# Output projection by seven half-block products per pair of token tiles, with the sampled tokens on four groups of PE columns

## The chip, the cores and the metric

The kernel runs on one core of one Trainium2 chip. The metric is the time of one execution on the device, in microseconds (us). All data are float32. The engines are called as the profile calls them: PE (TensorE, matmuls; PEld are its weight loads), DVE (VectorE), ACT (ScalarE), POOL (GpSimd) and SP (SyncE, which here issues most DMAs).

## The reference, cut to what matters

The program is one step of a one-layer decoder on 1024 prompt tokens and 32 sampled tokens (8 sequences of 4), with a model width of 1024. The part that matters here is its end:

```python
mixed = (gate_a * jnp.einsum('bte,ed->btd', o_a, w_branch_a)
         + gate_b * jnp.einsum('bte,ed->btd', o_b, w_branch_b))
x_new = x + jnp.einsum('btd,de->bte', mixed, w_out).astype(x.dtype)
...
y_prompt = rmsnorm(hp, final_gain)
y_sample = rmsnorm(hs, final_gain)
```

`o_a` and `o_b` are the results of the two attention branches, `mixed` is 1056 x 1024 (prompt and sampled tokens together), and `w_out` is 1024 x 1024. `rmsnorm` divides each token's row by the root of its mean square and multiplies by the gain.

## The kernel before, in words

The stages run one after the other: norm, gated delta rule with its projections, K/V, prompt attention, sampled attention, merge. The change touches `stage_merge` alone (from line 2543 on). Orders are written out by hand: each engine has its own program, and semaphores join them.

**Merge pairs.** `stage_merge` goes through NP = 16 pairs of weight columns: four of branch a, four of branch b, eight of the gates (`MERGE_PAIRS`). Each pair is computed already by seven products of half blocks in place of eight (`product`, line 2679). POOL forms the sums of weight blocks (`sums`, lines 2760 to 2765), DVE and POOL the sums of activation blocks (`sources`, lines 2802 to 2805 and 2771 to 2777), and DVE adds the products up as it reads them from PSUM (line 2833). After each gate pair ACT takes tanh, and DVE's `mix(j)` (lines 2813 to 2818) makes column block j of `mixed`: two scalar_tensor_tensor of 528 elements, one of 1056 and a tensor_tensor of 1056. `mixes` counts the finished blocks, eight in all. The last, `mix(7)`, runs after the last product of the last pair.

**Output projection.** PE's `project` (line 2705) takes nine token tiles (eight of 128 prompt tokens, then one of the 32 sampled ones) in two halves of 512 output columns. For each of the 18 outputs it accumulates eight matmuls, one for each block of 128 rows of `w_out`. A float32 matmul appears in the trace as two instructions, so 18 x 8 matmuls are 288. The eight PSUM banks are used in turn; from output 8 on PE waits for the read of the output eight before it (`summed`).

**Behind the projection.** For each tile DVE adds 0.5 times the two outputs to x (line 2847, 512 elements each), ACT squares the row with its sum (line 2746), POOL takes the power -0.5 (lines 2794 and 2795), and DVE multiplies by the root and the gain (line 2853), one tile behind. SP stores the result (line 2651) and loads the next x tile into the same buffer; three x buffers lie in the weight tile `W[0]`.

**The loads of `w_out`.** SP issues them in the turn of pair 9 (lines 2642 to 2644): rows 0 to 3 go to `early`, which lies in `oBT`, rows 4 to 6 to `late`, in `TA`, and row 7 to `Wo7`.

Of the kernel before, what the change touches and what calls it, by code (L numbers as in the profile page):

```python
# [2515 lines left out]
MERGE_PAIRS = [("a", m) for m in range(KT // 2)] + [("b", m) for m in range(KT // 2)] + [("g", j) for j in range(KT)]  # L2516
HALF, QUARTER = T // 2, T // 4
# [25 lines left out]
def stage_merge(nc, g, x_prompt, x_sample, w_in, w_branches, w_out, final_gain, y_prompt, y_sample):  # L2543
# [8 lines left out]
    with ExitStack() as ctx:  # L2552
# [3 lines left out]
        def sem(name):  # L2556
# [4 lines left out]
        TA = sb("TA", [P, 3 * 4 * HALF])  # L2561
# [15 lines left out]
        x_loaded = [sem(f"x_loaded{n}") for n in range(NX)]  # L2577
        y_stored = [sem(f"y_stored{n}") for n in range(NX)]
# [3 lines left out]
        summed, squared, rooted, p_step, y_ready = (  # L2582
            sem("summed"), sem("squared"), sem("rooted"), sem("p_step"), sem("y_ready"))
        block = ctx.enter_context(nc.Block())

        def x_tile(prompt, sample, t):
            if t < PT:
                return prompt[0, t * P:(t + 1) * P, :]
            return sample.rearrange("b s n -> (b s) n")

        def rows(t):
            return P if t < PT else SAMPLE
# [41 lines left out]
        def _(sp):  # L2634
# [11 lines left out]
            for t in range(NX):  # L2646
                sp.dma_start(xt[t], x_tile(x_prompt, x_sample, t)).then_inc(x_loaded[t], 16)
            for t in range(TT):
                r = rows(t)
                sp.wait_ge(y_ready, t + 1)  # L2650
                sp.dma_start(x_tile(y_prompt, y_sample, t), xt[t % NX][0:r]).then_inc(y_stored[t % NX], 16)
                if t + NX < TT:
# [3 lines left out]
            for n in range(NX):  # L2656
                sp.wait_ge(y_stored[n], 16 * len(range(n, TT, NX)))
# [379 lines left out]
```

## Time and profile before

| what | us |
|---|---|
| median of three runs | 2071.52 |
| lowest and highest of the three | 2070.17 and 2077.94 |
| the profiled execution, its own time | 2074.22 |
| span of the profiled execution | 2072.4 |
| output projection on PE, first matmul to last | 1942.17 to 2065.90 |

The span reaches from the first to the last recorded instruction; the execution's own time holds also what lies around it. Positions in the trace are microseconds from the span's start. "Releaser" is what ended an engine's idle time. The profile's granted clock (PEclk) is 1.00 when PE has its upper level of 2.4 GHz and 0.50 at the lower one of 1.2 GHz.

### The profile page before, as it was taken

How to read it: one execution, taken by the hardware profiler on the slowest of the kernel's cores; microseconds unless marked ns; L12 is line 12 of the kernel's file. 1: busy time of each engine (PE TensorE's matmuls, PEld its weight loads, DVE VectorE, ACT ScalarE, POOL GpSimd, SP SyncE). 2: the span in 40 equal slices, each digit the busy share in tenths (PEclk: the TensorE clock that was granted, in tenths of full speed). 3: DMA queues.
4: the chain of work that ended last, by engine and by line, in shares of the span. 5: the costliest groups of instructions: out<-in, count | busy, mean ns of one | idle time of the engine just before them, and what ended most of it. 6: DMA issues, size and time to landing. Idle time of an engine off the chain costs nothing. (4 is left out here: it accounts for less than half of the span.)

```text
span 2072.4 us, 38005 instructions
## 1 busy us (share of the span) xinstructions
PE 1982.0 (96%) x16233; PEld 1413.5 (68%) x16233; DVE 955.1 (46%) x2287; ACT 584.6 (28%) x1477; POOL 240.2 (12%) x220
## 2 busy tenths in 40 slices
PE   8899999999999999999999999799888999999998
PEld 5566667676767666657777776655666888888643
DVE  4546464646465564222666667534334123333212
ACT  3324232323232333102544455423351000111000
POOL 1001010101001010100000000022223523111000
PEclk9899999999999999999999999989998999999999
DMA  5101010101111002023100000199692114111021
GB/s 147 41 12 53 22 43 22 44 23 43 31 44 31 24 12 83 18 103 101 37 12 11 11 12 1 60 325 318 257 379 104 41 30 134 41 41 41 31 81 56
DMA packets 121786, 151.37 MB, mean 73 GB/s; under 512 B 28003, under 2 KB 105227, under 8 KB 113084
## 3 DMA queue, kind: packets, MB, share of 16 engines
q1 hardware_dynamic: 110756, 76.78, 12.6%
q0 software_dynamic: 10864, 72.16, 9.6%
q8 instruction: 130, 2.13, 0.4%
q14 instruction: 36, 0.29, 0.0%
HBM read 136.83 MB, written 16.26 MB: 74 GB/s over the span
## 5 line engine op out<-in xcount | busy, mean ns | idle before, releaser
L870 PE MATMUL g_ps<-hT,W 128*128 128x352 f32 x1440 | 496.8, 474 | 0.2
L870 PEld LDWEIGHTS g_ps<-hT,W 128*128 128x128 f32 x1440 | 252.1, 192 | 101.9 <-issue 5.5
L1708 PE MATMUL p_ps<-hT,Wpair 128*128 128x352 f32 x384 | 127.7, 461 | 0.9 <-PEq L1438 0.6
L691 POOL TENSOR_TENSOR g_ss<-g_ss,g_half 128x18 f32<-128x18 f32 x8 | 25.8, 3224 | 627.8 <-DVE g_ss L1185 627.8
L2833 DVE TENSOR_TENSOR m_TA<-m_ps,m_TA 128x528 f32<-128x528 f32 x56 | 38.9, 706 | 129.0 <-PE m_ps L2679 129.0
L1158 DVE SCALAR_TENSOR_TENSOR KV<-X,taps,KV 128x1024 f32<-128x1024 f32 x72 | 92.0, 1278 | 0.8
L1855 ACT ACTIVATE p_Ps<-p_Ps,p_nmx 128x128 f32<-128x128 f32 (+7 forms) x64 | 49.7, 777 | 144.8 <-DVE p_nmx L1886 144.8
L2327 ACT COPY s_XT<-s_ps 128x512 f32<-128x512 f32 x128 | 66.5, 597 | 70.0 <-PE s_ps L2112 69.9
L1708 PEld LDWEIGHTS p_ps<-hT,Wpair 128*128 128x128 f32 x384 | 66.9, 192 | 24.6 <-issue 0.8
L1741 PE MATMUL p_ps<-slcT,W 64*128 64x256 f32 (+1 forms) x320 | 79.2, 376 | 0.8 <-ACT W L1841 0.8
L2112 PE MATMUL s_ps<-identity,s_G 128*128 128x128 f32 x512 | 66.0, 283 | 12.8 <-ACT s_XT L2327 9.7
L1886 DVE CUSTOM_DVE_ANT_0 p_Ps<-p_ps,p_ctile 128x128 f32<-128x128 f32 (+7 forms) x64 | 48.4, 756 | 55.2 <-PE p_ps L1741 55.0
L2112 PEld LDWEIGHTS s_ps<-identity,s_G 128*128 128x128 f32 x512 | 56.3, 144 | 24.8 <-ACT s_XT L2327 11.3
L1741 PEld LDWEIGHTS p_ps<-slcT,W 64*128 64x128 f32 x320 | 54.7, 186 | 24.2 <-issue 18.8
L1901 DVE COPY p_PTs<-p_ps 128x512 f32<-128x512 f32 (+3 forms) x96 | 53.5, 558 | 37.6 <-PE p_ps L1751 34.0
L1741 PE MATMUL p_ps<-winT,W 64*128 64x256 f32 (+1 forms) x288 | 69.0, 364 | 0.0
L2705 PE MATMUL m_ps<-oBT,m_mixed 128*128 128x512 f32 (+1 forms) x144 | 64.8, 592 | 0.0
L775 ACT ACTIVATE g_Ot<-g_ps,g_co 128x128 f32<-128x128 f32 x64 | 23.5, 367 | 140.8 <-PE g_ps L1073 140.8
L1317 DVE COPY g_vn<-g_ps 128x128 f32<-128x128 f32 x64 | 18.5, 289 | 97.0 <-PE g_ps L1065 74.6
L768 ACT ACTIVATE g_tok<-g_ps,g_co 128x128 f32<-128x128 f32 (+1 forms) x72 | 21.1, 367 | 138.4 <-PE g_ps L900 138.4
L2679 PE MATMUL m_ps<-hT,WS 128*128 128x264 f32 x256 | 58.9, 386 | 0.0
L2679 PE MATMUL m_ps<-hT,m_WS 128*128 128x264 f32 x256 | 58.9, 386 | 0.0
(468 smaller groups left out, 3910.6 us busy)
## 6 DMA issues: line engine op xcount, KB each, us to landing
W<-in_w_in_dram SPq DMA_DIRECT2D x32, 512.0 KB, 3.9
n_x<-in_x_prompt_dram SPq DMA_DIRECT2D x8, 512.0 KB, 7.0
g_S<-in_state_gdn_dram SPq DMA_DIRECT2D x8, 512.0 KB, 5.4
out_dram<-g_S POOLq DMA_DIRECT2D x8, 512.0 KB, 3.8
Wpair<-in_w_in_dram SPq DMA_DIRECT2D x16, 256.0 KB, 3.4
WS<-in_w_in_dram SPq DMA_DIRECT2D x8, 512.0 KB, 4.6
m_WS<-in_w_in_dram SPq DMA_DIRECT2D x8, 512.0 KB, 4.6
WS<-in_x_prompt_dram SPq DMA_DIRECT2D x8, 512.0 KB, 3.3
```

The source lines that it names most:

```text
L870: ins = pe.matmul(ps[:, k.bank, 0:w], W[:, c_, kt, :], hT[:, kt, t0:t0 + w], start=kt == 0, stop=kt == KT - 1)
L1158: v.scalar_tensor_tensor(yp, xp, scale, yp, ALU.mult, ALU.add).then_inc(y_half if j == CONV - 1 else y_tap, 1)
L1708: ins = pe.matmul(ps[:, fill_bank(n), 0:w], W[:, "qz".index(x), kt, :], hT[:, kt, t0:t0 + w], start=kt == 0, stop=kt == KT - 1)
L1741: ins = pe.matmul(out, q, k, start=True, stop=True)
L1855: act.activation(Ps[m % 2][:, 0:w], Ps[m % 2][:, 0:w], ACT.Exp, scale=-1.0, bias=nmx[:, m % 2, 1:2], accum_out=rs[:, qt % 2, 1, gr:gr + 1] ...
L1886: v.tensor_tensor_reduce(Ps[m % 2][:, 0:w], s_slc[:, 0:w], c["causal"][:, SEQ - w:SEQ], 1.0, BIG, ALU.add, ALU.min, nmx[:, m % 2, 1:2]).th ...
L1901: v.tensor_copy(PTs[gr][:, ts[0]:ts[-1] + 1, :].rearrange("p t q -> p (t q)"), sT[:, 0:len(ts) * P]).then_inc(s_free, 1)
L2112: ins = pe.transpose(ps[:, k.bank, j * P:(j + 1) * P], G[half][:, (4 * q + j) * P:(4 * q + j + 1) * P], g.ident)
L2327: act.copy(to.rearrange("p j n -> p (j n)"), ps[:, k.bank, :]).then_inc(x_emptied, 1)
L2679: ins = pe.matmul(bank[:, q, :], A[:, slot, kt, :], src[:, kt, q * QUARTER:(q + 1) * QUARTER], start=kt == 0, stop=kt == n - 1)
L2705: ins = pe.matmul(ps[0:r, n % 8, :], mixed[:, kt, t * P:t * P + r], Wo[kt][:, h * 512:(h + 1) * 512], start=kt == 0, stop=kt == KT - 1)
L2833: v.tensor_tensor(to, banks(p, k), of, ALU.add).then_inc(dve_read, 1)
```

## The change

The prompt tokens are taken as four pairs of token tiles (p and p + 4), the rows of `w_out` as two halves of four blocks, its columns as two halves of 512: a 2 x 2 block product, done by seven products in place of eight for each pair. Left operands are `MA11`, `MA12`, `MA22` and the sums `SB1` to `SB4`; right operands are `B11`, `B21`, `B22` and the sums `TB1` to `TB4`. Each product (`out`) is one bank of 128 x 512, accumulated over four row blocks. The order on PE is: p1 for all four pairs, the sampled tokens, p2 for all four pairs, then p6, p7, p5, p4, p3 for each pair.

- The four `SB` sums are tensor_tensor of 4 x 512 elements for all pairs at once, on DVE, after `mix(7)`. The four `TB` sums have the same size and run on POOL after the last product of the merge pairs. PE waits for all four `SB` and two `TB` before the first p6, for the third `TB` before p7 and the fourth before p4.
- ACT copies p1 to `u1` with a factor of 0.5. POOL adds `u1` to x, and later `u2` and `u3`; DVE forms `u2` from p6 and `u3` from p7 and reads p5 twice, p4 and p3 once.
- The 32 sampled tokens take four groups of 32 PE columns: group q computes output columns 256q to 256q + 255 and writes partitions 32q to 32q + 31 of one bank, so 32 matmuls of 128x32 by 128x256. Their row of squares is summed over the groups by a matmul with a constant (`fold`) of one column.
- Every x tile has a buffer of its own (in `oAT`, for the sampled ones in `W[0]`), and is loaded as soon as `mix(t)` has freed it. The sampled tile is loaded and stored by four DMAs. Four loads of `fold` and four of `gain_q` are added behind those of `w_out`; `late` now holds rows 4 to 7.
- The last result is that of tile 3, 128 rows; before it was the sampled tile, 32 rows.

```diff
-        TA = sb("TA", [P, 3 * 4 * HALF])
+        TA = sb("TA", [P, 5 * HALF + 4 * D])
...
-        Wo7 = sb("Wo7", [P, D])
+        gain_q, fold = sb("gain_q", [P, QCOLS]), sb("fold", [P, P])
...
-        late = TA[:, 5 * HALF:5 * HALF + 3 * D].rearrange("p (k n) -> p k n", k=3)
+        late = TA[:, 5 * HALF:5 * HALF + 4 * D].rearrange("p (k n) -> p k n", k=4)
         early = oBT[:].rearrange("p r t -> p (r t)")[:, 0:4 * D].rearrange("p (k n) -> p k n", k=4)
-        Wo = [early[:, kt, :] for kt in range(4)] + [late[:, kt, :] for kt in range(3)] + [Wo7[:]]
-        NX = 3
-        xt = [W[0][:].rearrange("p s k n -> p (s k n)")[:, n * D:(n + 1) * D] for n in range(NX)]
-        junk = hT[:, 0, 0:D]
+        B11, B12, B21, B22 = (w[:, :, h * 512:(h + 1) * 512] for w in (early, late) for h in range(2))
+        TB = TH[:].rearrange("p s k n -> p (s k n)")[:, 0:3 * 2048].rearrange("p (s k n) -> p s k n", s=3, k=4)
+        w_flat = [w[:].rearrange("p s k n -> p (s k n)") for w in W]
+        TB1, TB2, TB4 = (TB[:, n] for n in range(3))
+        TB3 = w_flat[0][:, 0:2048].rearrange("p (k n) -> p k n", k=4)
+        h_flat = hT[:].rearrange("p k t -> p (k t)")
+        SB1, SB2, SB4 = (h_flat[:, n * 2048:(n + 1) * 2048].rearrange("p (k n) -> p k n", k=4) for n in range(3))
+        MA11, MA12, MA21, MA22 = (mixed[:, 4 * k:4 * k + 4, 512 * r:512 * r + 512] for r in range(2) for k in range(2))
+        SB3 = MA21
+        u1 = [w_flat[1][:, n * 512:(n + 1) * 512] for n in range(4)]
+        u2 = [h_flat[:, 6144 + n * 512:6144 + (n + 1) * 512] for n in range(4)]
+        u3 = [TA[:, n * 512:(n + 1) * 512] for n in range(4)]
+        junk = w_flat[1][:, 2048:2048 + D]
+        xt = [oAT[:, t, 0:D] for t in range(PT)] + [w_flat[0][:, 2048:2048 + QCOLS]]
+        OUT = [("p1", p) for p in range(4)] + [("s", 0)] + [("p2", p) for p in range(4)]
+        OUT += [(x, p) for p in range(4) for x in ("p6", "ss", "p7", "p5", "p4", "p3") if x != "ss" or p == 0]
+        RO = Line(list(range(8)), OUT)
+        DONE = [PT] + [t for p in range(4) for t in (p + 4, p)]
+        at_done = {t: n + 1 for n, t in enumerate(DONE)}
...
+        def quarter(q):
+            return slice(SAMPLE * q, SAMPLE * (q + 1)), slice(QCOLS * q, QCOLS * (q + 1))
+
+        def out_bank(x, p):
+            return RO.at(x, p).bank
+
+        def added(x, p):
+            return p + 1 if x == "y11" else 5 + 3 * p + ("y12", "y22", "y21").index(x)
...
                     sp.dma_start(early, wo_rows[:, 0:4, :]).then_inc(wo_loaded, 16)
-                    sp.dma_start(late, wo_rows[:, 4:7, :]).then_inc(wo_loaded, 16)
-                    sp.dma_start(Wo7[:], wo_rows[:, 7, :]).then_inc(wo_loaded, 16)
+                    sp.dma_start(late, wo_rows[:, 4:8, :]).then_inc(wo_loaded, 16)
+                    c0 = sum(v.size // P for v in itertools.islice(const_parts().values(), 5))
+                    for q in range(4):
+                        rows, cols = quarter(q)
+                        sp.dma_start(fold[:, rows], g.consts[:, c0:c0 + SAMPLE]).then_inc(fold_loaded, 16)
+                        sp.dma_start(gain_q[rows, :], final_gain[cols].partition_broadcast(SAMPLE)
+                                     ).then_inc(gain_loaded, 16)
             sp.wait_ge(filled, 7 * (NP - 1))
...
+            xs, ys = (a.rearrange("b s n -> (b s) n") for a in (x_sample, y_sample))
+            for q in range(4):
+                rows, cols = quarter(q)
+                sp.dma_start(xt[PT][rows], xs[:, cols]).then_inc(x_loaded[PT], 16)
+            for t in range(PT):
+                sp.wait_ge(mixes, t + 1)
+                sp.dma_start(xt[t], x_prompt[0, t * P:(t + 1) * P, :]).then_inc(x_loaded[t], 16)
+            for n, t in enumerate(DONE):
+                sp.wait_ge(y_ready, n + 1)
+                if t < PT:
+                    sp.dma_start(y_prompt[0, t * P:(t + 1) * P, :], xt[t]).then_inc(y_stored, 16)
+                else:
+                    for q in range(4):
+                        rows, cols = quarter(q)
+                        sp.dma_start(ys[:, cols], xt[PT][rows]).then_inc(y_stored, 16)
+            sp.wait_ge(y_stored, 16 * (PT + 4))
...
+            def out(x, p, left, right):
+                k = RO.at(x, p)
+                n = OUT.index((x, p))
+                if n < 8:
+                    pe.wait_ge(dve_read, dve_reads(7 * NP - 4 + n // 2))
+                elif n < 12:
+                    pe.wait_ge(o_kept, n - 7)
+                else:
+                    pe.wait_ge(o_read, n - 11)
+                for kt in range(4):
+                    if x == "p2" and kt == 3:
+                        pe.wait_ge(mixes, KT)
+                    ins = pe.matmul(ps[:, k.bank, :], left[:, kt, p * P:(p + 1) * P], right[:, kt, :],
+                                    start=kt == 0, stop=kt == 3)
+                ins.then_inc(o_filled, 1)
+
+            pe.wait_ge(wo_loaded, 32)
+            pe.wait_ge(mixes, 4)
+            for p in range(4):
+                out("p1", p, MA11, B11)
+            pe.wait_ge(dve_read, dve_reads(7 * NP - 2))
+            for kt in range(KT):
+                if kt == KT - 2:
+                    pe.wait_ge(mixes, KT - 1)
+                if kt == KT - 1:
+                    pe.wait_ge(mixes, KT)
+                for q in range(4):
+                    rows, cols = quarter(q)
+                    ins = pe.matmul(ps[rows, out_bank("s", 0), 0:QCOLS], mixed[:, kt, SEQ:T],
+                                    (early if kt < 4 else late)[:, kt % 4, cols], start=kt == 0, stop=kt == KT - 1)
+            ins.then_inc(o_filled, 1)
+            for p in range(4):
+                out("p2", p, MA12, B21)
+            for p in range(4):
+                if p == 0:
+                    pe.wait_ge(sb_ready, 4)
+                    pe.wait_ge(tb2_ready, 2)
+                out("p6", p, SB2, TB2)
+                if p == 0:
+                    pe.wait_ge(o_kept, OUT.index(("ss", 0)) - 7)
+                    pe.wait_ge(fold_loaded, 64)
+                    pe.wait_ge(squared, 1)
+                    pe.matmul(ps[:, out_bank("ss", 0), 0:1], fold[:], ss[:, PT:TT], start=True, stop=True).then_inc(o_filled, 1)
+                    pe.wait_ge(tb2_ready, 3)
+                out("p7", p, SB3, TB3)
+                out("p5", p, SB1, TB1)
+                if p == 0:
+                    pe.wait_ge(tb2_ready, 4)
+                out("p4", p, MA22, TB4)
+                out("p3", p, SB4, B22)
...
+            for p in range(4):
+                act.wait_ge(o_filled, RO.at("p1", p).full)
+                act.activation(u1[p], ps[:, out_bank("p1", p), :], ACT.Copy, scale=0.5).then_inc(o_kept, 1)
+            for n, t in enumerate(DONE):
+                act.wait_ge(o_read, OUT.index(("s", 0) if t == PT else ("p4", t - 4) if t >= 4 else ("p3", t)) - 3)
+                if n:
+                    act.wait_ge(squared, n)
+                act.activation(junk[:, 0:xt[t].shape[1]], xt[t], ACT.Square, accum_out=ss[:, t:t + 1]).then_inc(squared, 1)
...
+
+            def root(t):
+                col = slice(t, t + 1)
+                if t < PT:
+                    gp.wait_ge(squared, at_done[t])
+                    step(gp.tensor_scalar(rstd[:, col], ss[:, col], 1.0 / D, EPS, ALU.mult, ALU.add))
+                else:
+                    gp.wait_ge(o_read, OUT.index(("ss", 0)) - 3)
+                gp.tensor_tensor(rstd[:, col], rstd[:, col], half[:], ALU.pow).then_inc(rooted, 1)
+
+            def add(t, h, u):
+                to = xt[t][:, h * 512:(h + 1) * 512]
+                gp.tensor_tensor(to, to, u, ALU.add).then_inc(x_added, 1)
+
+            gp.wait_ge(filled, 7 * NP)
+            gp.wait_ge(wo_loaded, 32)
+            gp.tensor_tensor(TB1, B12, B11, ALU.subtract).then_inc(tb2_ready, 1)
+            gp.wait_ge(tb2_ready, 1)
+            gp.tensor_tensor(TB2, B22, TB1, ALU.subtract).then_inc(tb2_ready, 1)
+            gp.tensor_tensor(TB3, B22, B12, ALU.subtract).then_inc(tb2_ready, 1)
+            for p in range(4):
+                gp.wait_ge(o_kept, p + 1)
+                gp.wait_ge(x_loaded[p], 16)
+                add(p, 0, u1[p])
+            gp.wait_ge(tb2_ready, 2)
+            gp.tensor_tensor(TB4, B21, TB2, ALU.subtract).then_inc(tb2_ready, 1)
+            for p in range(4):
+                gp.wait_ge(o_read, OUT.index(("p6", p)) - 3)
+                add(p, 1, u2[p])
+                if p == 0:
+                    root(PT)
+                gp.wait_ge(o_read, OUT.index(("p7", p)) - 3)
+                gp.wait_ge(x_loaded[p + 4], 16)
+                add(p + 4, 1, u3[p])
+                add(p + 4, 0, u3[p])
+                for t in (p + 4, p):
+                    root(t)
...
+
+            def half_row(t, h):
+                return xt[t][:, h * 512:(h + 1) * 512]
+
+            def scaled(t):
+                y = xt[t]
+                v.wait_ge(rooted, at_done[t])
+                v.scalar_tensor_tensor(y, y, rstd[:, t:t + 1], gain[:] if t < PT else gain_q[:], ALU.mult, ALU.mult
+                                       ).then_inc(y_ready, 1)
+
+            def taken(x, p, to, of):
+                v.scalar_tensor_tensor(to, ps[:, out_bank(x, p), :], 0.5, of, ALU.mult, ALU.add).then_inc(o_read, 1)
+
+            v.wait_ge(mixes, KT)
+            v.tensor_tensor(SB1, MA21, MA22, ALU.add).then_inc(sb_ready, 1)
+            v.wait_ge(sb_ready, 1)
+            v.tensor_tensor(SB2, SB1, MA11, ALU.subtract).then_inc(sb_ready, 1)
+            v.tensor_tensor(SB3, MA11, MA21, ALU.subtract).then_inc(sb_ready, 1)
+            v.wait_ge(sb_ready, 2)
+            v.tensor_tensor(SB4, MA12, SB2, ALU.subtract).then_inc(sb_ready, 1)
+            v.wait_ge(gain_loaded, 80)
+            v.wait_ge(o_filled, RO.at("s", 0).full)
+            v.wait_ge(x_loaded[PT], 64)
+            v.scalar_tensor_tensor(xt[PT], ps[:, out_bank("s", 0), 0:QCOLS], 0.5, xt[PT], ALU.mult, ALU.add
+                                   ).then_inc(o_read, 1)
+            for p in range(4):
+                v.wait_ge(o_filled, RO.at("p2", p).full)
+                v.wait_ge(x_added, added("y11", p))
+                taken("p2", p, half_row(p, 0), half_row(p, 0))
+            for p in range(4):
+                v.wait_ge(o_filled, RO.at("p6", p).full)
+                v.wait_ge(o_kept, p + 1)
+                taken("p6", p, u2[p], u1[p])
+                if p == 0:
+                    v.wait_ge(o_filled, RO.at("ss", 0).full)
+                    v.tensor_scalar(rstd[:, PT:TT], ps[:, out_bank("ss", 0), 0:1], 1.0 / D, EPS, ALU.mult, ALU.add
+                                    ).then_inc(o_read, 1)
+                v.wait_ge(o_filled, RO.at("p7", p).full)
+                v.wait_ge(o_read, OUT.index(("p6", p)) - 3)
+                taken("p7", p, u3[p], u2[p])
+                if p == 0:
+                    scaled(PT)
+                else:
+                    scaled(p + 3)
+                    scaled(p - 1)
+                v.wait_ge(o_filled, RO.at("p5", p).full)
+                bank = ps[:, out_bank("p5", p), :]
+                v.wait_ge(x_added, added("y12", p))
+                v.scalar_tensor_tensor(half_row(p, 1), bank, 0.5, half_row(p, 1), ALU.mult, ALU.add).then_inc(gate_steps, 1)
+                v.wait_ge(x_added, added("y22", p))
+                taken("p5", p, half_row(p + 4, 1), half_row(p + 4, 1))
+                v.wait_ge(o_filled, RO.at("p4", p).full)
+                v.wait_ge(x_added, added("y21", p))
+                taken("p4", p, half_row(p + 4, 0), half_row(p + 4, 0))
+                v.wait_ge(o_filled, RO.at("p3", p).full)
+                v.wait_ge(gate_steps, 3 * KT + p + 1)
+                taken("p3", p, half_row(p, 1), half_row(p, 1))
+            scaled(7)
+            scaled(3)
```

## Rows read from the trace of the kernel before

**Rows 1.** The page: the span and the busy time of each engine.

```profile
span 2072.4 us, 38005 instructions
...
PE 1982.0 (96%) x16233; PEld 1413.5 (68%) x16233; DVE 955.1 (46%) x2287; ACT 584.6 (28%) x1477; POOL 240.2 (12%) x220
```

**Rows 2.** The chain of waits, last stage: start us, us, what.

```profile
1879.87 62.30 PE m_ps L2679 x280
1942.17 123.73 PE m_ps L2705 x288
...
2065.93 0.69 DVE WS L2847
...
2066.64 1.06 ACT hT L2746
...
2068.71 1.27 DVE WS L2853
```

**Rows 3.** Groups by shape, output projection: count | busy us, mean ns | idle.

```profile
L2705 PE MATMUL m_ps<-oBT,m_mixed 128*128 128x512 f32 x128 | 57.5, 592 | 0.0
...
L2705 PE MATMUL m_ps<-oBT,m_mixed 128*32 128x512 f32 x16 | 7.2, 594 | 0.0
```

**Rows 4.** Line L2203, then line L2244, in a window: PE busy, PEld busy, PEclk.

```profile
1477.20:1479.00 1.80, 1.75 (x16) 0.42 (x16) 1.00 0.00 0
...
1486.75:1488.55 1.80, 1.76 (x64) 1.72 (x64) 1.00 0.87 214
```

**Rows 5.** Line L2244: duration ns min/median/max of its weight loads.

```profile
L2244 PEld LDWEIGHTS s_ps<-s_G,s_area x512: 106/110/177, 1486.8 to 1572.2; 128*32 128x32 f32 x171
```

**Rows 6.** Timeline of DVE, where the last merge pair ends.

```profile
1943.63 1.33 DVE L2813 SCALAR_TENSOR_TENSOR oAT<-m_TA,oAT 128x528 f32<-128x528 f32 x2 [0.71 <-ACT m_TA L2729]
...
1946.16 1.26 DVE L2818 TENSOR_TENSOR m_mixed<-m_mixed,oAT 128x1056 f32<-128x1056 f32 x1
```

**Rows 7.** Timeline of DVE, where the merge stage begins.

```profile
1590.33 1.26 DVE L2802 TENSOR_TENSOR m_TA<-oAT 128x1056 f32<-128x1056 f32 x1 [0.53 <-PEq L1966]
1591.63 2.20 DVE L2804 TENSOR_TENSOR m_TA<-oAT,m_TA 128x1056 f32<-128x1056 f32 x1
...
1598.23 3.41 DVE L2805 TENSOR_TENSOR oAT<-oAT 128x2112 f32<-128x2112 f32 x1
```

**Rows 8.** Timeline of POOL, the same stretch and what follows.

```profile
1590.48 2.23 POOL L2760 TENSOR_TENSOR WS<-WS 128x512 f32<-128x512 f32 x1
...
1606.09 1.26 POOL L2763 TENSOR_TENSOR m_WS<-m_WS 128x512 f32<-128x512 f32 x1
...
1608.55 4.65 POOL L2771 TENSOR_TENSOR m_TH<-hT 128x2112 f32<-128x2112 f32 x1
```

**Rows 9.** Line L2833: duration ns min/median/max, first and last start us.

```profile
L2833 DVE TENSOR_TENSOR m_TA<-m_ps,m_TA x56: 696/707/708, 1750.0 to 1942.2; 128x528 f32<-128x528 f32 x56
```

**Rows 10.** Windows of PE, idle and behind it, with the granted clock (PEclk).

```profile
1463.00:1465.70 2.70, 0.00 (x0) 0.88 0.90 289
...
1468.00:1471.00 3.00, 3.00 (x16) 0.50 0.67 279
1482.90:1484.20 1.30, 0.00 (x0) 1.00 0.78 101
1484.20:1488.00 3.80, 3.55 (x64) 1.00 0.78 272
```

**Rows 11.** Timeline of SP, loads of the merge stage.

```profile
1745.93 0.61 SPq L2644 DMA_DIRECT2D m_Wo<-in_w_out_dram  x1
1767.76 0.99 SPq L2534 DMA_DIRECT2D WS<-in_w_in_dram  x2
```

**Rows 12.** DMA issues of the last stage: KB each, median us to landing.

```profile
out_dram<-WS SPq DMA_DIRECT2D x8, 512.0 KB, 2.6
...
out_dram<-WS SPq DMA_DIRECT2D x1, 128.0 KB, 1.9
```

More of the change, by code:

```diff
@@ L2576, in stage_merge @@
         wo_loaded, gain_loaded = sem("wo_loaded"), sem("gain_loaded")
-        x_loaded = [sem(f"x_loaded{n}") for n in range(NX)]
-        y_stored = [sem(f"y_stored{n}") for n in range(NX)]
+        x_loaded = [sem(f"x_loaded{n}") for n in range(TT)]
+        fold_loaded, y_stored = sem("fold_loaded"), sem("y_stored")
+        sb_ready, tb2_ready, o_kept, o_read, x_added = (
+            sem("sb_ready"), sem("tb2_ready"), sem("o_kept"), sem("o_read"), sem("x_added"))
         filled, act_read, dve_read, s_ready = sem("filled"), sem("act_read"), sem("dve_read"), sem("s_ready")
@@ L2642, in _ @@
                     sp.dma_start(early, wo_rows[:, 0:4, :]).then_inc(wo_loaded, 16)
-                    sp.dma_start(late, wo_rows[:, 4:7, :]).then_inc(wo_loaded, 16)
-                    sp.dma_start(Wo7[:], wo_rows[:, 7, :]).then_inc(wo_loaded, 16)
-            sp.wait_ge(filled, 7 * (NP - 1))
[L2646 to L2652, printed above, removed]
-                    sp.wait_ge(y_stored[t % NX], 16 * (t // NX + 1))
-                    sp.dma_start(xt[t % NX][0:rows(t + NX)], x_tile(x_prompt, x_sample, t + NX)
-                                 ).then_inc(x_loaded[t % NX], 16)
@@ L2699, in _ @@
                 product(6, S4, b22)
-            def project(n, k0, k1):
-                t, h = divmod(n, 2)
-                r = rows(t)
-                for kt in range(k0, k1):
-                    ins = pe.matmul(ps[0:r, n % 8, :], mixed[:, kt, t * P:t * P + r], Wo[kt][:, h * 512:(h + 1) * 512],
-                                    start=kt == 0, stop=kt == KT - 1)
-                if k1 == KT:
-                    ins.then_inc(o_filled, 1)
-            pe.wait_ge(wo_loaded, 48)
-            pe.wait_ge(dve_read, 7 * (NP - 1) + 3)
@@ L2712, in _ @@
-            pe.wait_ge(mixes, KT - 1)
-            for n in range(2):
-                project(n, 0, KT - 1)
-            pe.wait_ge(mixes, KT)
-            for n in range(2):
-                project(n, KT - 1, KT)
-            for n in range(2, 2 * TT):
-                if n >= 8:
-                    pe.wait_ge(summed, n - 7)
-                project(n, 0, KT)
+            def out(x, p, left, right):
[13 more added lines that the diff above has]
+                ins.then_inc(o_filled, 1)
@@ L2740, in _ @@
             gate(NP - 1)
-            for t in range(TT):
-                r = rows(t)
-                act.wait_ge(summed, 2 * t + 2)
-                if t:
-                    act.wait_ge(squared, t)
-                act.activation(junk[0:r], xt[t % NX][0:r], ACT.Square, accum_out=ss[0:r, t:t + 1]).then_inc(squared, 1)
+            for p in range(4):
[6 more added lines that the diff above has]
+                act.activation(junk[:, 0:xt[t].shape[1]], xt[t], ACT.Square, accum_out=ss[:, t:t + 1]).then_inc(squared, 1)
         @block.gpsimd
@@ L2790, in _ @@
                 sums(p)
-            for t in range(TT):
-                r = rows(t)
-                gp.wait_ge(squared, t + 1)
-                step(gp.tensor_scalar(rstd[0:r, t:t + 1], ss[0:r, t:t + 1], 1.0 / D, EPS, ALU.mult, ALU.add))
-                gp.tensor_tensor(rstd[0:r, t:t + 1], rstd[0:r, t:t + 1], half[0:r], ALU.pow).then_inc(rooted, 1)
+            def root(t):
[32 more added lines that the diff above has]
+                    root(t)
         @block.vector
```

29 lines of the change are left out of this document (2 added, 27 removed).

## The prediction

> **What bounds the kernel now.** I read the page first, then the chain of waits. The page [rows 1] shows PE busy for 96% of a span of 2072.4 us, DVE for 46%. The chain [rows 2] shows what the end hangs on in the last stage: 62.30 us of line L2679 (the merge pairs), then 288 matmul instructions of L2705 in 123.73 us without a gap, then a tail on other engines. So the projection is PE's own time. Per instruction it is 123.73 / 288 = 0.4296 us, which is 512 columns twice at 2.4 GHz (0.427). The reader should take this and not the 592 ns mean of the groups [rows 3], which is one instruction's latency; successive ones overlap. The groups also show that a sampled tile with 32 stationary columns pays as much as a full one (594 and 592 ns). The tail [rows 2]: the last matmul ends at 2065.90, DVE starts at 2065.93 and ends the last scaling at 2068.71 + 1.27 = 2069.98, so 4.08 us, and 2.42 us more go to the store and the closing of the span.
>
> **The matmuls.** Removed: 288 instructions, 123.73 us. Added:
>
> - Seven products x 4 pairs x 4 row blocks = 112 matmuls, 224 instructions of 512 columns: 224 x 0.4296 = 96.23 us.
> - The sampled tokens: 32 matmuls, 64 instructions of 256 columns. One after the other that is 64 x 0.2148 = 13.75 us, as before. If the four column groups run at once it is a quarter, 3.44 us. The kernel has that form already: in L2203, 16 instructions of 128*32 by 512 columns are busy for 1.75 us, against 16 x 0.4296 = 6.87 in a row; in L2244, 64 instructions of 128*32 by 128 columns, with a different stationary and moving operand for each group and the same order (row block outside, group inside), take 1.76 us against 64 x 0.1074 = 6.87 [rows 4]. Both are 3.9 times faster. I take 3.5 us; the ends are 3.4 and 13.75.
> - The one-column matmul with `fold`: two instructions, between 0 and 0.3 us; I take 0.1. Changing in and out of column groups: 0 to 0.4; L2203's windows show no loss to it, I take 0.1.
>
> Sum: 99.9 in place of 123.7, so 23.8 us less on PE, if PE is never kept waiting.
>
> One rule speaks against this term. L2244's weight loads last 110 ns each in the median [rows 5], 64 of them 7.0 us. The Trainium skill (TensorE: Matmul & The Clock Gate, Part 3: Packing small matmuls) says that weight loads overlap running matmuls only where the row group differs, and here all four groups have the same rows. By that the loads would add up to 7.0 us to the 3.5. But all 64 loads of L2244 fit into 1.72 us [rows 4], so the trace contradicts it for this form; I keep 3.5 and a small chance for the rule.
>
> **What feeds PE: DVE and POOL get into each other's way.** Without contention there would be no stall. mix(7) ends at 1946.16 + 1.26 = 1947.4 [rows 6], and the sampled tokens need it only at 1942.17 + 13.75 (p1, 32 instructions) + 3.0 = 1958.9. The four `SB` sums of 2048 elements are, by the 1.26 us for 1056 elements plus 1.04 ns for each more, 2.3 us each, done at 1956.7; PE needs them at 1973.2. But the change places three POOL tensor_tensor of 2048 elements right there. From 512 elements in 1.26 us and 2112 in 4.65 [rows 8], one is 1.26 + 1536 x 2.12 ns = 4.5 us.
>
> Where the merge stage begins both engines ran such operations, each with two operands in SBUF, and there they excluded each other: on DVE 1056 elements take 1.26 us for the first and 2.20 for the next, 2112 elements 3.41 [rows 7]; on POOL 512 elements take 2.23 in place of 1.26 [rows 8]. Each is its own time plus the rest of the other engine's. The starts fit: the DVE operation from 1591.63 ends at 1593.83, which is POOL's end at 1592.71 plus 1.1. So they alternate, one instruction each; a blocked one then costs about 0.14 us less than alone (1.1 for 1056 elements on DVE). DVE's reads of PSUM, with one operand in SBUF, aren't touched: 56 of L2833 lie between 696 and 708 ns [rows 9].
>
> I play this out. POOL's TB1 starts with the last merge product, 1942.2, and holds until 1946.8. DVE's first part of mix(7), ready at 1943.63 [rows 6], runs 1946.8 to 1947.3; TB2 to 1951.7; DVE's second part to 1952.3; TB3 to 1956.7; DVE's 1056 elements to 1957.8; POOL's first add of u1 (512 elements, 1.13) to 1959.0; mix(7)'s last step to 1960.1, so 12.6 us later than before. PE, at the last row block of the sampled tokens from 1958.9, waits 1.2 us. Its p2 block of 13.75 us then ends at 1974.4. Meanwhile: POOL add to 1961.2, SB1 to 1963.3, add, SB2 to 1966.6, add, SB3 to 1969.9, TB4 (asked for at 1967.8) to 1974.3, SB4 to 1976.4. PE's first p6 waits for all four `SB`: 2.1 us. Together 3.3 us of stall. The ends: 0, if the two don't exclude each other with operations this long, and 5.5, if blocked operations keep their fixed 0.14 us and each handover costs as much again.
>
> **What stays hidden.** From p6 on each pair takes PE five products, 5 x 3.44 = 17.2 us. DVE has per pair six reads of PSUM at 0.69 and two scalings at 1.27 [rows 2], 6.7 us; POOL three adds (1.26 each) and the roots, some 5.3 us; even fully exclusive that is 12 us of 17.2. A bank is needed again eight products (27 us) later, so no read is late. ACT's p1 copies are done within a microsecond of p1. The `u1` adds precede DVE's reads of p2 by the order above. x tiles are loaded pair by pair during the merge pairs. SP's eight added DMAs follow the `w_out` loads, issued by 1746.54; the next weight load waits until 1767.76 [rows 11], so 21 us of cover against eight issues, 5 us at the 0.61 of the last one; beyond that cover they would delay POOL's sums.
>
> **The tail.** The same chain follows the last matmul (p3 of pair 3), with 128 rows; rows cost nothing on these engines, so 4.08 us. DVE has to scale tile 7 in between (1.27), in its wait for the square and root: it fits between 0.72 and 2.8 us after the matmul. The last store is 512 KB in place of 128: 2.6 against 1.9 us [rows 12], and it may overlap tile 7's, issued two us earlier. I take +0.8, ends +0.4 and +1.5.
>
> **The sum.** -23.8 + 3.3 + 0.8 = -19.7 us. The profiled execution had 2074.22 us of its own, so 2054.5 for it; it stood 2.7 us above the median of the three runs shown, 2071.52. Against the median: 2051.8 us. With all low ends (-24.2, no stall, +0.4) it is 2047.7; with all high ends except serial column groups (-23.2, +5.5, +1.5) 2055.3.
>
> **The rivals.**
>
> 1. No contention. Price: the 3.3 us come back, 2048.5 us. For it: operations of 2048 elements beside each other don't occur in the trace; POOL's first sum at 1590.48 let DVE's through first, so the order can differ. Against it: [rows 7, 8].
> 2. The sampled tokens don't run in parallel. Serial matmuls give 2051.8 + 10.3 = 2062; by serial weight loads 2051.8 + 7.0 = 2058.8. Against both: [rows 4].
> 3. The stalls cost clock for a short while. Behind an idle stretch of 2.7 us PE was granted 0.50 and kept it through 3 us of full work; behind one of 1.3 us it kept 1.00 [rows 10]. My stall of 2.1 us lies between. Three to six us at half clock cost 1.5 to 3 us more: 2053.3 to 2054.8.
> 4. Slower than before: the same drop, but lasting. From the wait before p6 on, PE has 4 x 17.2 = 68.7 us of work. At the lower level throughout it would take twice that: +68.7, 2120 us. The time saved is used up once 19.7 us of work has run at half clock. Against it: the projection is dense work, and the trace shows 1.00 throughout such work.
> 5. The change doesn't do what it says: the sampled tokens' bank or the copies make PE wait in each pair. Each microsecond of wait before p6 in all four pairs is 4 us. The 5 us of slack per pair speak against it: 2053 to 2060.
>
> **How the numbers follow.** My forecast with its own range, 2049.5 to 2054.5: 0.58. Rival 1: 0.15. Rival 3: 0.12. Rival 2: 0.07. Rival 5: 0.05. Rival 4: 0.03. The range for 8 in 10 takes in rivals 1 and 3: 2047 to 2057. What a measurement of this kernel can tell from no change is 0.5%, 10.4 us: faster means below 2061.2. All of the forecast and rivals 1 and 3 are, and most of 5 and 2: 0.94 faster, 0.03 the same, 0.03 slower.
>
> **What would show it.** In the changed kernel's chain: 224 instructions of 512 columns at 0.43 us; a window over the sampled tokens' 64 instructions of about 3.5 us (10.5 or 13.8 would be rival 2). POOL's three sums at about 4.5 us each, DVE's first part of mix(7) stretched from 0.7 to about 3.7 us, and `SB` sums at 3.3 to 6.5 us rather than 2.3 (all at 2.3: rival 1). Two idle stretches of PE, about 1.2 us ahead of the last sampled row block and 2 us ahead of p6, with the granted clock behind them (rival 3, 4). No idle PE from then on (rival 5). Last matmul to end of span about 7.3 us. The forecast is wrong if the projection, from first matmul to last, isn't near 103 us.

## The result and the profile after

The changed kernel took 2063.86 us (median of 15 runs, 2055.91 to 2069.76), the kernel before 2073.35 (median of 15, 2068.65 to 2080.87; the three runs shown ahead of the prediction are among them). The ratio is 0.9951 with an interval of 0.9937 to 0.9965: 9.5 us gained, where 19.7 were forecast and 2057 was the upper end of the range. Later runs of the same two kernels gave 0.9951 (0.9935 to 0.9966) again.

The page of the changed kernel, answering [rows 1]: span, busy time, and the granted clock in 40 slices of 52 us.

```profile
span 2067.2 us, 38089 instructions
...
PE 1965.2 (95%) x16235; PEld 1409.2 (68%) x16235; DVE 994.2 (48%) x2303; ACT 587.0 (28%) x1481; POOL 284.9 (14%) x239
...
PEclk9899999999999999999999999989997999999999
```

The profiled execution took 2069.02 us, 5 above its median. Part of that lies ahead of everything the change touches: its merge stage began at 1596.09 (before: 1590.33, [rows 7]), and over all profiles of this study that start moves between 1585 and 1599. So I compare executions by **the phase**: from the start of the first projection matmul to the end of the span. Before, that matmul started at

```profile
1942.01 3.60 PE L2705 MATMUL m_ps<-oBT,m_mixed 128*128 128x512 f32 x8
```

in the timeline of PE of the kernel before, so its phase is 2072.4 - 1942.0 = 130.4 us. In the changed kernel it started at 1947.77, and the phase is 2067.2 - 1947.8 = 119.4: 11.0 us shorter. Forecast was 110.7. From first projection matmul to last it is 112.3 us (1947.77 to 2060.10), where the prediction named 103 as its test.

The chain of waits of the changed kernel, answering [rows 2] (start us, us, what):

```profile
1949.39 8.65 DVE oAT L2903 x2
1958.04 15.00 DVE m_mixed L2905
...
1973.06 1.27 DVE m_mixed L2908
...
1974.38 1.08 PE m_ps L2756 x8
1975.46 19.17 PE m_ps L2740 x40
1994.63 0.11 PE m_ps L2770 x2
1994.74 65.36 PE m_ps L2740 x152
...
2060.12 0.70 DVE oAT L2939
...
2062.94 1.28 DVE oAT L2935
```

Before, the chain stayed on PE from 1942.17 to 2065.90. Now it goes over DVE before the last eight instructions of the sampled tokens: line 2905 is the third step of `mix(7)`, and it takes 15 us. The timeline of DVE answers [rows 6], where the same three steps ran from 1943.63 to 1947.42:

```profile
1949.39 8.65 DVE L2903 SCALAR_TENSOR_TENSOR oAT<-m_TA,oAT 128x528 f32<-128x528 f32 x2 [0.71 <-ACT m_TA L2785]
1957.96 15.06 DVE L2905 SCALAR_TENSOR_TENSOR m_mixed<-m_TA,m_mixed 128x1056 f32<-128x1056 f32 x1
1973.06 1.26 DVE L2908 TENSOR_TENSOR m_mixed<-m_mixed,oAT 128x1056 f32<-128x1056 f32 x1
1974.35 2.29 DVE L2942 TENSOR_TENSOR hT<-m_mixed 128x2048 f32<-128x2048 f32 x1
```

and this is POOL at the same time (L2865, L2867, L2868, L2874: TB1, TB2, TB3, TB4; L2861: the four adds of u1):

```profile
1948.02 4.53 POOL L2865 TENSOR_TENSOR m_TH<-oBT 128x2048 f32<-128x2048 f32 x1 [39.27 <-PE m_ps L2706]
1952.62 4.85 POOL L2867 TENSOR_TENSOR m_TH<-m_TA,m_TH 128x2048 f32<-128x2048 f32 x1
1957.44 5.12 POOL L2868 TENSOR_TENSOR WS<-m_TA,oBT 128x2048 f32<-128x2048 f32 x1
1962.49 4.97 POOL L2861 TENSOR_TENSOR oAT<-oAT,m_WS 128x512 f32<-128x512 f32 x4
1967.40 4.51 POOL L2874 TENSOR_TENSOR m_TH<-m_TA,m_TH 128x2048 f32<-128x2048 f32 x1
```

Read the two together. DVE's first part of mix(7) waits for TB1's end (1952.55), its second for TB2's (1957.47), and it ends at 1958.04. TB3, whose row starts at 1957.44, stands beside it for that 0.57 us and ends at 1962.56. Up to here it is the alternation that I had played out. But the step of 1056 elements, asked for at 1957.96, isn't let in behind TB3. The four adds run one behind the other, 4.97 us for all four, and TB4 behind them, at full speed; DVE comes in when POOL has nothing left, at 1971.91, and ends 1.1 us later. On PE (timeline) that is

```profile
1947.77 13.90 PE L2740 MATMUL m_ps<-oBT,m_mixed 128*128 128x512 f32 x32
...
1963.35 1.48 PE L2756 MATMUL m_ps<-m_TA,m_mixed 128*32 128x256 f32 x24
1974.38 1.08 PE L2756 MATMUL m_ps<-m_TA,m_mixed 128*32 128x256 f32 x8 [9.55 <-DVE m_mixed L2908]
1975.39 15.81 PE L2740 MATMUL m_ps<-m_TA,m_mixed 128*128 128x512 f32 x32
```

one idle stretch of 9.55 us, and behind it a slow start. The windows of PE show why (last columns: granted clock, DMA share, GB/s):

```profile
1969.00:1972.00 3.00, 0.00 (x0) 0.50 0.00 0
1974.40:1979.00 4.60, 4.60 (x13) 0.50 0.30 114
1980.00:1985.00 5.00, 5.00 (x13) 1.00 0.00 0
```

The clock fell to 0.50 within the idle stretch and came back at about 1979. The eight instructions took 1.08 us, and the 40 behind them 19.17; at the upper clock, in the variant "Only the adds behind the last mix" below, they take 0.64 and 17.36. So the stall's price is 9.55 + 0.44 + 1.81 = 11.8 us in place of my 3.3.

The rest came as forecast. From 1994.74 on PE never idles. The tail from the last matmul (2060.10) to the end is 7.1 us (7.3 forecast, 6.5 before), with the same chain of 4.1 us on the other engines and a 512 KB store that lands in 2.6 us, as the DMA issues (KB each, us to landing) show beside [rows 12]:

```profile
out_dram<-oAT SPq DMA_DIRECT2D x8, 512.0 KB, 2.6
...
out_dram<-WS SPq DMA_DIRECT2D x4, 32.0 KB, 1.6
```

### The profile page after: what moved, and what is told of

The parts are those of the page before. It is cut to its first block and busy times, and to the rows that moved or that the text cites. A ratio compares the mean times of both kernels' runs of the same rounds, so it can differ in the third digit from the quotient of the medians.

```text
span 2067.2 us, 38089 instructions
## 1 busy us (share of the span) xinstructions
PE 1965.2 (95%) x16235; PEld 1409.2 (68%) x16235; DVE 994.2 (48%) x2303; ACT 587.0 (28%) x1481; POOL 284.9 (14%) x239
## 5 line engine op out<-in xcount | busy, mean ns | idle before, releaser
L1741 PEld LDWEIGHTS p_ps<-slcT,W 64*128 64x128 f32 x320 | 54.7, 186 | 24.2 <-issue 18.8
L1612 POOL DMA_INDIRECT s_G<-in_cache_v_cmp_dram,idx x16 | 15.0, 936 | 379.7 <-POOLq L1630 357.8
```

The costliest lines, as they stand in the source:

```text
L1741: ins = pe.matmul(out, q, k, start=True, stop=True)
```

## The experiments

All ratios are against the kernel before on the same chip. "Phase" is as above. Each kernel has one profile unless more are named, so a wait or a phase is that of one execution; the medians are over all runs.

**The changed kernel again.** No edit.

> The changed kernel unaltered, beside its variants on the same chip. Both theories: about 10 us below the kernel before; one idle stretch of PE of about 9.5 us ahead of the last sampled row block, at the lower clock behind it. If DVE's long wait (15 us for an operation of 1056 elements) is a fixed consequence of the order in which POOL's queue is filled, this profile shows it again within 0.2 us; if it is chance in who gets the port, it is another length here.

Measured: 2063.82 us (8 runs, 2054.04 to 2067.91), ratio 0.9951. The profiled execution took 2054.04, with a phase of 110.8 us. Its DVE timeline:

```profile
1951.62 5.64 DVE L2905 SCALAR_TENSOR_TENSOR m_mixed<-m_TA,m_mixed 128x1056 f32<-128x1056 f32 x1
1957.29 2.22 DVE L2908 TENSOR_TENSOR m_mixed<-m_mixed,oAT 128x1056 f32<-128x1056 f32 x1
1959.54 3.25 DVE L2942 TENSOR_TENSOR hT<-m_mixed 128x2048 f32<-128x2048 f32 x1
1962.83 3.24 DVE L2944 TENSOR_TENSOR hT<-hT,m_mixed 128x2048 f32<-128x2048 f32 x1
1965.99 3.35 DVE L2945 TENSOR_TENSOR m_mixed<-m_mixed 128x2048 f32<-128x2048 f32 x1
1969.27 6.60 DVE L2947 TENSOR_TENSOR hT<-m_mixed,hT 128x2048 f32<-128x2048 f32 x1
```

POOL's four adds beside it, which took 4.97 us above:

```profile
1956.11 11.09 POOL L2861 TENSOR_TENSOR oAT<-oAT,m_WS 128x512 f32<-128x512 f32 x4
```

and PE's:

```profile
1959.56 0.64 PE L2756 MATMUL m_ps<-m_TA,m_mixed 128*32 128x256 f32 x8 [1.07 <-DVE m_mixed L2908]
1960.13 14.00 PE L2740 MATMUL m_ps<-m_TA,m_mixed 128*128 128x512 f32 x32
1975.92 3.70 PE L2740 MATMUL m_ps<-m_TH,hT 128*128 128x512 f32 x8 [1.79 <-DVE hT L2947]
```

The same program, but here the step of 1056 elements was let in behind TB3 (5.64 us in place of 15.06), and from then on the engines alternate: `SB1` to `SB3` at 3.3 us, `SB4`, asked for with TB4 ahead of it, 6.60. PE idled 1.07 us ahead of the last sampled row block (forecast 1.2) and 1.79 us ahead of p6 (forecast 2.1), the phase is 110.8 (forecast 110.7). So what I forecast exists, as one of the forms that this kernel takes. The expectation offered that the order of the queues fixes the length of the wait; it doesn't.

Two more profiles of the unaltered kernel:

> The changed kernel unaltered, one more profile. Theory A: one of two pictures, either DVE's operation of 1056 elements waits some 15 us (TB3, four adds, TB4) and PE idles 9.5 us, or it waits 5.6 us and PE idles 1.1 and 1.8 us; nothing between for that operation but those where an add lets it in. From first projection matmul to the end 119.4 or 110.8 us.

> The changed kernel unaltered, a fourth profile of it. So far from first projection matmul to the end: 119.4, 110.8 and 120.1 us, two with DVE's operation of 1056 elements waiting 15 us and one with 5.6. Expected is one of the two pictures again, the long one rather (119 to 120).

Measured: 2058.65 and 2062.6 us (one run each), phases 120.1 and 120.2 us; the DVE timelines show the long picture both times, first

```profile
1946.96 15.05 DVE L2905 SCALAR_TENSOR_TENSOR m_mixed<-m_TA,m_mixed 128x1056 f32<-128x1056 f32 x1
```

then

```profile
1950.76 15.05 DVE L2905 SCALAR_TENSOR_TENSOR m_mixed<-m_TA,m_mixed 128x1056 f32<-128x1056 f32 x1
```

That makes four profiles, three long and one short, nothing between. 2058.65 us with a phase of 120.1 shows also that one execution's time doesn't tell the picture: its merge stage began at 1585.

**TB sums behind the last mix.**

```diff
+            gp.wait_ge(mixes, KT)
             gp.wait_ge(filled, 7 * NP)
             gp.wait_ge(wo_loaded, 32)
             gp.tensor_tensor(TB1, B12, B11, ALU.subtract).then_inc(tb2_ready, 1)
```

> One wait added on POOL: the first TB sum starts only when the last mix is done (all eight blocks of mixed). Theory A (POOL keeps the shared port as long as its next instruction is ready, and DVE is let in only where POOL itself has to wait): the last mix takes 4 us as in the kernel before, no wait at the sampled tokens, but DVE's SB sums are now the ones shut out, by TB2, TB3, the four adds and TB4 in a row; SB4 ends about 4 us late and PE idles some 4 us ahead of p6; about 6 to 8 us faster than the changed kernel. Theory B (the two alternate, one instruction each, and the long wait in the changed kernel was something else): SB4 is done in time, no idle PE at all, 12 us faster than the changed kernel.

Measured: 2058.56 us (6 runs, 2058.17 to 2063.57), ratio 0.9927 (0.9911 to 0.9943), phase 115.9. DVE (timeline):

```profile
1955.06 6.63 DVE L2946 TENSOR_TENSOR m_mixed<-m_mixed 128x2048 f32<-128x2048 f32 x1
1961.62 16.07 DVE L2948 TENSOR_TENSOR hT<-m_mixed,hT 128x2048 f32<-128x2048 f32 x1
```

and PE:

```profile
1977.75 6.42 PE L2740 MATMUL m_ps<-m_TH,hT 128*128 128x512 f32 x8 [5.45 <-DVE hT L2948]
```

`SB2` and `SB3` alternate with TB1 to TB3, then `SB4` stands for 16 us: for the rest of TB3, and then for the same five operations. That is neither pure theory, but the long picture in another place and with another kind of operation (a tensor_tensor of 2048 elements). PE idled 5.45 us ahead of p6; the eight instructions behind took 6.42 us in place of 3.60, the clock's price again. The variant is 5.3 us faster than the changed kernel on that chip, where theory A said 6 to 8 and theory B 12.

**TB sums behind the SB sums.**

```diff
+            gp.wait_ge(sb_ready, 4)
             gp.wait_ge(filled, 7 * NP)
             gp.wait_ge(wo_loaded, 32)
```

> One wait added on POOL: the first TB sum starts only when all four SB sums are done, so that no long POOL operation lies beside a long DVE operation. Both theories of the port: TB1 to TB3 are done 22.8 us after the last mix (9.2 for SB, 13.6 for TB), 3 us before PE's first p6 needs them; no idle PE in the projection, no fall of the clock, the projection in about 100.3 us from first to last matmul, 12 us faster than the changed kernel and 22 us faster than the kernel before. If the lost time isn't due to DVE and POOL beside each other, it stays lost: no more than 2 us better than the changed kernel.

Measured: 2051.80 us (4 runs, 2051.49 to 2053.47), ratio 0.9890 (0.9871 to 0.9909), phase 107.5. The last mix step, the first and the last `SB` sum on DVE:

```profile
1946.49 1.26 DVE L2909 TENSOR_TENSOR m_mixed<-m_mixed,oAT 128x1056 f32<-128x1056 f32 x1
1947.78 2.29 DVE L2943 TENSOR_TENSOR hT<-m_mixed 128x2048 f32<-128x2048 f32 x1
...
1954.52 2.28 DVE L2948 TENSOR_TENSOR hT<-m_mixed,hT 128x2048 f32<-128x2048 f32 x1
```

and the chain:

```profile
1942.50 13.73 PE m_ps L2740 x32
1956.23 3.59 PE m_ps L2756 x64
1959.83 17.36 PE m_ps L2740 x40
```

PE doesn't wait, and no mix step or `SB` sum is stretched. The phase is 11.9 us below that of the first profile, and the stall there came to 11.8: the whole loss was DVE's long operations beside POOL's. This phase is 22.9 us shorter than before's; the forecast without its stall, -23.8 + 0.8, is 23.0. With the next one it is the fastest version.

**Only the adds behind the last mix.**

```diff
             gp.tensor_tensor(TB3, B22, B12, ALU.subtract).then_inc(tb2_ready, 1)
+            gp.wait_ge(mixes, KT)
             for p in range(4):
                 gp.wait_ge(o_kept, p + 1)
```

> One wait added on POOL: TB1 to TB3 as in the changed kernel, but the four adds of u1 wait for the last mix. Theory A (DVE gets in only where POOL has to wait): the operation of 1056 elements ends 1.1 us after TB3, about 5.7 us after its start in place of 15; mixed is complete about 9 us earlier than in the changed kernel, just when PE needs it; then the adds and TB4 shut out the SB sums, and PE idles 2 to 4.5 us ahead of p6; 7 to 9 us faster than the changed kernel. Theory C (an operation of 1056 elements on DVE is too long to be let in beside any POOL queue, whatever waits): no gain in mixed, less than 2 us faster.

Measured: 2051.07 us (5 runs, 2049.24 to 2055.14), ratio 0.9885 (0.9868 to 0.9903), phase 107.8. On DVE:

```profile
1955.69 5.70 DVE L2906 SCALAR_TENSOR_TENSOR m_mixed<-m_TA,m_mixed 128x1056 f32<-128x1056 f32 x1
1961.42 1.26 DVE L2909 TENSOR_TENSOR m_mixed<-m_mixed,oAT 128x1056 f32<-128x1056 f32 x1
```

With POOL waiting there, the step came in right behind TB3, as theory A said, and theory C falls. The second half of the expectation missed: 2 to 4.5 us of idle PE ahead of p6, and 7 to 9 us faster than the changed kernel, where 12.8 were measured. By theory A the adds, with no wait of POOL between them, should have shut DVE out. Instead DVE and POOL alternated over all four (13.21 us in place of 4.97), `SB4` was done at 1974.8 before TB4 began, and PE idled 0.18 us in all.

**POOL waits for its own last operation.** Waits of an engine on an increment of its own, nothing moved:

```diff
+            gp.wait_ge(tb2_ready, 2)
             gp.tensor_tensor(TB3, B22, B12, ALU.subtract).then_inc(tb2_ready, 1)
+            gp.wait_ge(tb2_ready, 3)
             for p in range(4):
+                if p:
+                    gp.wait_ge(x_added, p)
                 gp.wait_ge(o_kept, p + 1)
...
+            gp.wait_ge(x_added, 4)
             gp.wait_ge(tb2_ready, 2)
             gp.tensor_tensor(TB4, B21, TB2, ALU.subtract).then_inc(tb2_ready, 1)
```

> The changed kernel with waits of POOL on its own previous operation in front of TB3, of each add of u1 and of TB4, nothing else. Theory A (a waiting DVE operation is let in where POOL has to wait, and is sometimes passed over where POOL's next instruction is already there): DVE and POOL alternate in every execution, the last row block of the sampled tokens waits 1.1 us, p6 1.8 to 2.1 us, as in the execution of the unaltered kernel that took 2054.0; median 2055, and the spread of the runs falls to that of the upstream stages. Rival (which engine gets the port is chance at each boundary, own waits or not): median 2062 to 2065 as unaltered, runs from 2054 to 2069.

Measured: 2058.92 us (6 runs, 2056.88 to 2064.77), ratio 0.9926 (0.9901 to 0.9951), phase 110.8. DVE's step:

```profile
1958.65 5.71 DVE L2910 SCALAR_TENSOR_TENSOR m_mixed<-m_TA,m_mixed 128x1056 f32<-128x1056 f32 x1
```

The short picture, with 1.15 and 1.77 us of idle PE. The median is above the 2055 expected and below the rival's 2062 to 2065. The profiled execution's projection began at 1948.5, 7 us later than in the 2054.04 one, with the same phase. The interval takes in the unaltered kernel's 0.9951 as well as 0.9906, which a gain of 19.6 us in every execution would give, so these runs alone don't tell the theory from its rival.

The same waits together with "TB sums behind the last mix":

> POOL's TB sums start after the last mix, and POOL waits for its own previous operation ahead of TB3, each add of u1 and TB4. In the variant without the own waits SB4 stood 16 us behind TB3, four adds and TB4. Theory A (DVE is passed over only where POOL's next instruction is already there): now SB4 is let in behind TB3, 6.6 us after its start, done 2 to 4 us before p6 needs it; no idle PE, 107.6 us from first projection matmul to the end, median 2051 to 2053. Rival (chance at each boundary): SB4 or SB3 waits through the adds in some executions, median 2055 to 2059.

Measured: 2055.54 us (4 runs, 2052.56 to 2058.03), ratio 0.9897 (0.9875 to 0.9919), phase 107.5. `SB4`, which had waited 16 us without them:

```profile
1967.35 6.72 DVE L2953 TENSOR_TENSOR hT<-m_mixed,hT 128x2048 f32<-128x2048 f32 x1
```

PE never idled, and `SB4` was done 3.8 us before p6, as theory A said. The median is not in its 2051 to 2053 but in the 2055 to 2059 of the rival (chance at each boundary). The ratio speaks less against it: 0.9897 is near the 0.9890 of the variant without waits on PE, and below the 0.9927 of the same variant without own waits.

And a single own wait, between TB3 and the first add:

> The changed kernel with a single own wait of POOL, between TB3 and the first add of u1; the adds and TB4 follow each other as before. In all executions where DVE waited 15 us it was passed over at that boundary first. If that boundary decides, this does as much as own waits everywhere: the operation of 1056 elements takes 5.6 us, 110.8 us from first projection matmul to the end. If each boundary can pass DVE over, a later operation of DVE (the last mix step or an SB sum) is found waiting through several adds, and the phase takes 111 to 119 us.

Measured: 2057.50 us (5 runs, 2055.81 to 2062.34), ratio 0.9915 (0.9894 to 0.9936), phase 110.8, the step at

```profile
1955.06 5.70 DVE L2906 SCALAR_TENSOR_TENSOR m_mixed<-m_TA,m_mixed 128x1056 f32<-128x1056 f32 x1
```

and every later operation alternating as in the 2054.04 execution. The interval leaves out the unaltered kernel's 0.9951 and takes in 0.9906, so here the runs say it too.

What these profiles show together is less than theory A. At the boundary between TB3 and the first add all four profiles in which POOL had to wait there (three with an own wait, one with a wait on the mix) show DVE let in, and so does one of five without. Where DVE was passed over, all five operations that followed went ahead of it; where it was let in, the engines alternated for as long as DVE had such operations. The own wait itself is short: in the last variant TB3 ends at 1959.64 and the first add starts at 1959.72, while in the first profile the add starts 0.07 us ahead of TB3's end. But a wait of POOL isn't needed to let DVE in. In seven profiles POOL had no wait between TB2 and TB3 while DVE was waiting, and DVE was let in there each time; between the adds POOL had nothing to wait for either in the 2054.04 execution, in the adds variant and in the last one, and DVE was let in each time. So "DVE gets in only where POOL has to wait" is refuted. That the wait at TB3's end is what did it there rests on four profiles against five. What makes that boundary different, what decided the one of five, and whether an own wait holds in every execution, stay open.

**The column groups.** Both on the variant with the TB sums behind the SB sums, where PE has no waits. First all 32 sampled matmuls in one group:

```diff
-            for kt in range(KT):
...
-                for q in range(4):
-                    rows, cols = quarter(q)
-                    ins = pe.matmul(ps[rows, out_bank("s", 0), 0:QCOLS], mixed[:, kt, SEQ:T],
+            for q in range(4):
+                rows, cols = quarter(q)
+                for kt in range(KT):
...
+                    ins = pe.matmul(ps[0:SAMPLE, out_bank("s", 0), 0:QCOLS], mixed[:, kt, SEQ:T],
```

> Built on the variant in which POOL's TB sums wait for the SB sums (nothing waits there, so only this term moves). All 32 sampled matmuls go to column group 0, one quarter after the other, into the same 32 partitions, so that the sampled tokens' output is left out but for one quarter. If the four column groups run at once, this costs 13.75 - 3.6 = 10.2 us: 2062 us. If the groups gave nothing, the same time as its base, 2051.8.

Measured: 2065.62 us (10 runs, 2055.57 to 2071.25), ratio 0.9952 (0.9933 to 0.9971), phase 117.8; the chain:

```profile
1964.56 13.93 PE m_ps L2756 x64
```

13.93 against 3.59 us, and the phase 10.3 us longer, as expected. The median is 3.6 above the 2062 expected; its runs spread over 16 us, and the profiled execution's merge stage began at 1599. This kernel leaves out three quarters of the sampled tokens' output; it serves for the time alone. Then the four groups kept, with the loop over them outside:

```diff
-            for kt in range(KT):
...
-                for q in range(4):
-                    rows, cols = quarter(q)
+            for q in range(4):
+                rows, cols = quarter(q)
+                for kt in range(KT):
...
                     ins = pe.matmul(ps[rows, out_bank("s", 0), 0:QCOLS], mixed[:, kt, SEQ:T],
```

> Same base. The four column groups stay, but the loop over them is outside and the loop over row blocks inside, so that eight matmuls (16 instructions) in a row go to one group. If PE overlaps only an instruction with the few behind it that go to other groups, this is nearly as slow as one group: 12 to 13.7 us for the sampled tokens, 2060 to 2062. If the groups alone matter and not the order, 3.6 us and 2051.8.

Measured: 2061.31 us (5 runs, 2059.68 to 2066.21), ratio 0.9935 (0.9911 to 0.9959), phase 115.3:

```profile
1963.02 11.43 PE m_ps L2756 x64
```

11.43 us, a little better than the 12 to 13.7 expected; the median is within the 2060 to 2062. So some three quarters of the gain need neighbours in the queue that go to different groups. In windows of 0.3 us mostly three or four of these instructions are under way; five or six are in three bursts, around 1966.0, 1968.7 and 1971.4, where the three changes of group fall if the groups take equal time. They are worth (13.93 - 11.43) / 3 = 0.8 us each.

## Why the prediction was wrong

- *What bounds the kernel, and the tail.* Right: PE's own time until the change, 224 instructions at 0.43 us, tail +0.6 for +0.8. (The matmul term's ends add up to -24.1 and -23.3, where the sum has -24.2 and -23.2; it changes nothing.)
- *The matmuls.* Right: 3.59 us for the sampled tokens against 3.5 taken, so rival 2 falls. The Trainium skill's rule (TensorE: Matmul & The Clock Gate, Part 3: Packing small matmuls) that weight loads overlap only where the row group differs fails here too: 64 loads of 110 ns in 3.59 us with their matmuls. The one-column matmul took 0.11 us for 0.1.
- *What feeds PE.* This is the step that failed. Half of it was right: two operations with both operands in SBUF, one on each engine, exclude each other, and the durations of TB1 to TB3 and of DVE's first two steps came out near the forecast. The failing sentence is "So they alternate, one instruction each". I drew it from a stretch in which they did, and gave the stall 3.3 us, with an upper end of 5.5 from adding handovers. In three of four profiles of the changed kernel DVE was passed over, PE idled 9.55 us, and with the clock the term was 11.8. An upper end for it would have been POOL's whole remaining queue ahead of one DVE operation: what is left of TB3, four adds and TB4, 4.6 + 5.0 + 4.5 us. I had those numbers. The Trainium skill's page (SBUF — State Buffer, SBUF: two separate sides) says that whichever starts first gets the shared pair for a whole instruction and the other blocks. The traces agree on the whole instruction (0.57 us of TB3's 5.12 are DVE's). Who comes next was not always the one that had waited longest: DVE had waited 4.5 us when the first add went ahead of it.
- *The clock.* Rival 3, with 0.12, is part of what happened: 0.50 behind the 9.55 us stall, 2.3 us in the first long profile, 2.9 in the second (19.82 + 1.08 against 17.36 + 0.64) and 3.1 in the third. Behind the 1.79 us stall of the short picture the granted clock stayed at 1.00, so [rows 10] served for the stall that I had forecast, and the real one was longer. Rival 4 didn't occur, and rival 1 (no contention) not in this kernel.
- *What stays hidden.* Right from p6 on, so rival 5 falls. SP's eight added DMA issues were done by about 1759 against a next load at 1773.5.
- *The range.* It covered the short picture (2054.0 us where it was profiled) and left out the long one, which had no chance of its own among the cases. The medians of the first comparison differ by 9.5 us, the phases by 10.2 to 11.0 in the long picture and by 19.6 in the short one; with starts of the merge stage that scatter over 14 us, medians don't resolve the shares of the two. That the profile of 2054.04 us fits the forecast to 0.1 us of phase is no luck, since both its stalls are where they were forecast and near their size; that an execution takes this form at all is not something the prediction accounted for.

## What to carry to other kernels

Where operations of two engines exclude each other, as DVE's and POOL's did here, don't take from one stretch of a trace that they take turns. Count what stands in the other engine's queue without a wait on you, and price a DVE operation on the critical path by all of it as the upper end, by one operation as the lower. A single added wait on the other engine, placed so that the long operations start only when the critical ones are done, turned some 10 us of gain into more than 20. And a stall ahead of dense matmuls can cost more than its length: look at the granted clock behind it.

## What was not expected of the hardware

- POOL kept a waiting DVE operation out for about 14 us in four profiles, with the rest of one operation and five more behind it, while a pause of POOL of 0.1 us at that boundary went with DVE being let in each time it was tried.
- A pause isn't needed: between TB2 and TB3, without one, all seven profiles in which DVE waited there show it let in.
- Whether DVE is passed over is not the same in every execution of one program: phases 119.4, 110.8, 120.1 and 120.2 us.
- Four column groups in float32 with different operands are 3.9 times as fast as one (3.59 against 13.93 us) with groups alternating in the queue, and 1.2 times (11.43) with eight matmuls per group in a row.
